# Encoder step on one core: sums of blocks moved behind the next pair's operands, and four waits moved

**Profile.** The page is one execution under the profiler, slowest core; times in us unless marked ns, Lnnn a source line. Parts: engine busy times, 40 slices in busy tenths (PEclk is TensorE's granted clock), DMA queues, the critical chain, the costliest instruction groups (busy, mean ns, idle before and its releaser), DMA issues.

```text
span 2763.6 us, 49111 instructions
## 1 busy us (share of the span) xinstructions
PE 2707.6 (98%) x19010; PEld 1817.0 (66%) x19010; DVE 1594.5 (58%) x3090; ACT 1290.8 (47%) x2469; POOL 315.0 (11%) x303
## 2 busy tenths in 40 slices
PE   8999999999989999999999999999999999999998
PEld 2466666666668887558996666666666666666665
DVE  5956463655546665776787677666677663211112
ACT  4956474746556664114556455445454452211111
POOL 2700000000027897000000000000000000000000
PEclk9999999999999999999999999999999999999999
DMA  8622222122374441556541111111111155223311
GB/s 286 201 92 78 80 76 103 51 79 70 117 199 119 119 187 47 213 215 178 145 124 47 62 62 49 58 62 46 62 62 54 54 203 170 79 92 92 95 43 42
DMA packets 214340, 291.09 MB, mean 105 GB/s; under 512 B 58704, under 2 KB 163152, under 8 KB 209312
## 3 DMA queue, kind: packets, MB, share of 16 engines
q1 hardware_dynamic: 204256, 277.44, 31.6%
q10 hardware_dynamic: 8848, 8.74, 0.9%
q0 software_dynamic: 1072, 2.65, 0.3%
HBM read 201.96 MB, written 89.46 MB: 105 GB/s over the span
## 4 chain that ended last, share of the span: by engine, by line
PE 85%; DVE 4%; ACT 4%; DMA 3%; issue 2%; POOL 1%; SPq 0%; DVEq 0%; ACTq 0%
PE ps L2485 73%; PE ps L2574 4%; PE ps L2561 3%; PE ps L2550 2%; DMA arena<-in_w_mod_rest 2%; POOL arena L879 1%; PE ps L2525 1%; PE ps L2588 1%; ACT arena L1256 1%; PE ps L2414 1%; DVE arena L1983 1%; DVE arena L2061 1%; DMA arena<-in_w_mod 1%; ACT arena L1263 1%; DVE arena L1699 0%
## 5 line engine op out<-in xcount | busy, mean ns | idle before, releaser
L2485 PE MATMUL ps<-arena 128*128 128x352 f16 (+1 forms) x15048 | 2086.3, 300 | 8.4 <-DVE arena L2175 2.4
L2485 PEld LDWEIGHTS ps<-arena 128*128 128x128 f16 x15048 | 1409.8, 97 | 685.3 <-issue 7.3
L2358 DVE SCALAR_TENSOR_TENSOR arena<-ps,arena 128x352 f32<-128x352 f32 (+1 forms) x64 | 29.9, 490 | 355.2 <-PE ps L2485 355.2
L1414 ACT ACTIVATE arena<-ps 128x352 f32<-128x352 f32 x264 | 119.6, 463 | 193.7 <-PE ps L2485 193.7
L1595 ACT ACTIVATE arena<-arena 128x352 f32<-128x352 f32 x48 | 23.8, 496 | 379.2 <-DVE arena L2358 379.2
L2588 PE MATMUL ps<-arena 128*128 128x424 f16 (+1 forms) x960 | 174.1, 343 | 1.9 <-DVE arena L2061 1.3
L2182 DVE SCALAR_TENSOR_TENSOR arena<-arena 128x512 f16<-128x512 f32 x154 | 103.8, 689 | 122.5 <-ACT arena L1378 122.5
L2574 PE MATMUL ps<-arena 128*128 128x64 f32 (+2 forms) x1200 | 148.3, 268 | 0.5 <-DVE arena L2025 0.5
L2588 PEld LDWEIGHTS ps<-arena 128*128 128x128 f16 x960 | 92.6, 97 | 83.0 <-issue 3.0
L1079 ACT ACTIVATE arena<-ps 128x352 f32<-128x352 f32 x192 | 83.0, 462 | 133.7 <-PE ps L2485 133.7
L2574 PEld LDWEIGHTS ps<-arena 128*128 128x128 f32 (+2 forms) x1200 | 142.2, 189 | 2.5 <-issue 0.6
(11 more groups left out here) (208 smaller groups left out, 2585.6 us busy)
## 6 DMA issues: line engine op xcount, KB each, us to landing
arena<-in_w_up SPq DMA_DIRECT2D x44, 512.0 KB, 3.8
ffn_hidden<-arena SPq DMA_DIRECT2D x44, 512.0 KB, 3.3
arena<-ffn_hidden SPq DMA_DIRECT2D x5, 3872.0 KB, 15.2
arena<-gates SPq DMA_DIRECT2D x8, 2112.0 KB, 9.5
arena<-in_w_proj SPq DMA_DIRECT2D x32, 512.0 KB, 4.5
gates<-arena SPq DMA_DIRECT2D x16, 1024.0 KB, 7.9
arena<-in_w_mod_rest SPq DMA_DIRECT2D x32, 512.0 KB, 5.1
arena<-in_w_down SPq DMA_DIRECT2D x7, 1408.0 KB, 6.9
```

The costliest lines, as they stand in the source:

```text
L1414: act.activation(fcp[(0, 1, 2, 0)[i]][q], ps[:, bank_of((0, 2, 3, 4)[i], q), 0:CF], ACT.Copy, scale=CSF)\
L2485: mm = pe.matmul(out, wt[:, k, wp, :], act_t[:, k, hp], start=(first and k == 0 and n == 0), stop=(last and k == K - 1 and n == 2), skip_g ...
```

**Timings so far.**

| | us |
|---|---|
| time, median of 3 runs (2763.64 to 2766.85) | 2764.35 |
| the profiled execution's own time | 2765.4 |
| its span in the profile | 2763.6 |
| TensorE (PE) busy | 2707.6, 98% |
| VectorE (DVE) busy | 1594.5, 58% |
| ScalarE (ACT) busy | 1290.8, 47% |
| GpSimd (POOL) busy | 315.0, 11% |

**Computes.**

```python
def modulate(x, g, shift, scale):
    return rmsnorm(x, g) * (1 + scale[:, None, :]) + shift[:, None, :]
...
            shift, scale, gate = adaln(c, mod_mix_w[l], mod_mix_b[l])
            h = modulate(x, norm_mix_g[l], shift, scale)
            q, k, v, rx, rg, ga, gb = jnp.split(h @ w_in[l], SPLIT_POINTS, axis=-1)
...
                attn, k_new, v_new = mixer_a_prompt(q, k, v, rel_bias_table[l])
...
            shift, scale, gate = adaln(c, mod_ffn_w[l], mod_ffn_b[l])
            h = modulate(x, norm_ffn_g[l], shift, scale)
            up, cf_new = causal_dwconv(h @ ffn_up_w[l], cf_prev, ffn_conv_w[l], ffn_conv_b[l])
```

**Modification.** Four waits move: the load of the row of c is issued earlier, ScalarE's wait for it and the tanh behind it come two units later (and so does the VectorE step that uses them), ScalarE's wait for the stores of the values comes behind two rows of copies, and the ninth pair's scaling is made by ScalarE alone, without GpSimd. In VectorE's stream `block_sums0(p)` moves from the end of pair p to the place behind the A low parts of pair p + 1, ahead of the normalisation of pair p + 2 (or of the sample copies).

```diff
@@ SyncE
             values_and_bias(0)
+            sp.wait_ge(p_filled, p_done(NR - 1, 4, 2))
+            for s in range(2):
+                sp.dma_start(crowv[:, s, :], a["c"][s:s + 1, :].to_broadcast([P, D])).then_inc(crow_loaded, 16)
             sp.wait_ge(p_filled, p_done(NR - 1, 6, 2))
             sp.wait_ge(q_stored, 32 * NJ)
             sp.wait_ge(k_stored, 32 * NJ)
-            for s in range(2):
-                sp.dma_start(crowv[:, s, :], a["c"][s:s + 1, :].to_broadcast([P, D])).then_inc(crow_loaded, 16)
@@ GpSimd
-            for e in range(2 * NP):
+            for e in range(2 * NP - 2):
                 modulate0(e)
@@ ScalarE, modulate0
-                for k in range(4):
+                for k in range(KT if src else 4):
@@ ScalarE, high0
-                    if c in (0, 7):
+                    if c in (0, 7) or p == NP - 1:
                         act.wait_ge(n_mod, 2 * p + h + 1)
@@ ScalarE, before and in the projection rounds
-            for b in range(2):
-                act.wait_ge(v_stored[b], 16 * VST[b])
...
                 for q in range(3):
                     copy(r, 1, q)
+                if r == 0:
+                    for b in range(2):
+                        act.wait_ge(v_stored[b], 16 * VST[b])
@@ ScalarE, attention
-                if g == 4:
+                if g == 6:
                     act.wait_ge(crow_loaded, 64)
                     act.wait_ge(th_stored[0], 32 * KT)
                     act.wait_ge(rnn_stored, 112 * NJ)
-                if 4 <= g < 8:
+                if 6 <= g < 10:
...
@@ VectorE, block_sums0
                 dve.wait_ge(n_mod, 2 * p + 2)
-                dve.wait_ge(n_modp, 2 + 2 * p + 2)
+                if p < NP - 1:
+                    dve.wait_ge(n_modp, 2 + 2 * p + 2)
@@ VectorE, the loop over pairs
                 if p == 0:
                     for t in token_tiles(1):
                         diagonal0(t)
+                if p:
+                    block_sums0(p - 1)
                 if p == NP - 1:
                     sample_columns()
                 else:
                     normed0(2 * p + 2)
                     normed0(2 * p + 3)
...
                 for t in token_tiles(p + 2):
                     diagonal0(t)
-                block_sums0(p)
+            block_sums0(NP - 1)
@@ VectorE, attention
-                if 6 <= g < 10:
+                if 8 <= g < 12:
...
```

More of the change, by code:

```diff
@@ L876, in modulate0 @@
                     pool.wait_ge(coef_ready, 2)
-                x, w, src = xr[e % NX], width0(e // 2), e // (2 * NP - 2)
+                x, w = xr[e % NX], width0(e // 2)
                 for k in range(4, KT):
-                    ins = pool.tensor_scalar(x[:, k, 0:w], x[:, k, 0:w], coefv[:, 0, 0, src, k:k + 1],
-                                             coefv[:, 0, 1, src, k:k + 1], ALU.mult, ALU.add)
+                    ins = pool.tensor_scalar(x[:, k, 0:w], x[:, k, 0:w], coefv[:, 0, 0, 0, k:k + 1],
+                                             coefv[:, 0, 1, 0, k:k + 1], ALU.mult, ALU.add)
                 ins.then_inc(n_modp, 1)
-            for e in range(2 * NP):
+            for e in range(2 * NP - 2):
                 modulate0(e)
@@ L1325, in _ @@
                     act.wait_ge(rnn_stored, 112 * NJ)
-                if 4 <= g < 8:
-                    act.activation(crow_th[:, 512 * (g - 4):512 * (g - 3)], crow[:, 512 * (g - 4):512 * (g - 3)], ACT.Tanh,
+                if 6 <= g < 10:
+                    act.activation(crow_th[:, 512 * (g - 6):512 * (g - 5)], crow[:, 512 * (g - 6):512 * (g - 5)], ACT.Tanh,
                                    scale=0.5).then_inc(crow_sig, 1)
@@ L2106, in _ @@
                     mask(g // NUNIT + 1)
-                if 6 <= g < 10:
-                    part = slice(512 * (g - 6), 512 * (g - 5))
-                    dve.wait_ge(crow_sig, g - 5)
+                if 8 <= g < 12:
+                    part = slice(512 * (g - 8), 512 * (g - 7))
+                    dve.wait_ge(crow_sig, g - 7)
                     dve.scalar_tensor_tensor(crow[:, part], crow_th[:, part], 1.0, crow[:, part], ALU.add, ALU.mult)\
```

**Forecast.** The prediction took a ring through VectorE, GpSimd and ScalarE to bound the operand stage, with TensorE busy nearly throughout behind it. 2764.35 + 17.5 (later projections) - 7.8 (stalls and clock) gave 2774 us, range 2768 to 2780.

**Outcome.** Change in run time: +0.16%.

The change made the kernel slower by a little: 2770.98 us (median of 22 runs, 2766.01 to 2776.34) against 2766.71 us for the kernel before (22 runs, 2760.72 to 2774.30). The ratio is 1.0016 with a 95% interval of 1.0010 to 1.0022, so 4.3 us. Single runs of one kernel scatter by more than that, and they go with the granted clock: of the 22 runs of the changed kernel the six fastest, 2766.01 to 2769.43 us, had a mean clock of 0.994 to 0.996, and the two at 0.991 took 2774.52 and 2776.26 us. The profiled executions have spans of 2763.6 us before and 2769.1 us after, 5.5 us apart.

A forecast was written before the change was run, and what follows sets the result against it.

The forecast's parts named there:

- The ring through GpSimd: Operand stage: loop of VectorE, GpSimd and ScalarE sets the 10.98 us turn; the moved sums add up to 2.84 us.
- What comes back from GpSimd: Operand stage: GpSimd shares its time with less VectorE work, which returns 0.5 us a turn.
- The turns in all: Operand stage: seven turns, each longer by about 1.9 us net, 13 us in all.
- The tail: End of operand stage: 2.7 us for sums ahead of the sample copies, 2 us for ScalarE's scaling and lower clock.
- The stall ahead of the second product: Projections: ScalarE no longer waits for the value stores ahead of the second product, gaining 2.31 us of TensorE.
- The start of attention: Attention's start: the 4.13 us stall mostly vanishes with the row of c loaded earlier; the clock gives some 1.5 us more.
- The strongest way to the other side: Operand stage: unseen slack, or GpSimd near 6.5 us; only 5 us lost, 2761.5 us; faster by over 0.2% given 0.06.

**Why the prediction was right, and where it was not.**

The prediction said 2774 us in a range of 2768 to 2780, and the time was 2770.98 us. The direction was right, and so was its form: a loss in the stage that makes the operands, larger than the gain from the moved waits. It gave 0.79 to a loss of over 0.2% and 0.15 to a change within 0.2%, and the loss was 0.16%; its difference of 9.7 us was measured as 4.3 us in the runs and 5.5 us in the traces.

The main cause of the outcome: the four sums of blocks (2.84 us of VectorE before) now stand where ScalarE waits for them in every pair, so a turn of the operand stage, that is one pair of token tiles, takes 12.46 us and not 10.98, and this outweighs what the moved waits give. ScalarE stands idle 1.04 us a turn for the first sum, and its four high parts of the operands made from the sums (the B group) take 2.56 us and not 2.18, because they come as the sums do (2.17 us in the kernel in which ScalarE's squares were moved ahead of them and the sums were ready). With the move of the sums alone the kernel was 10.4 us slower than before; with the four moved waits alone it was 4.1 us faster.

Point by point:

- **The ring through GpSimd.** The prediction took VectorE's normalisation, GpSimd's scaling, the last high part and the last low part as the ring (a loop of waits that comes back to its start once a turn) that sets a turn, and let the sums lengthen it, because GpSimd waits for the normalisation behind them. This step failed. With half of GpSimd's scaling left out the turn stayed at 12.46 us, and with the normalisation put back ahead of the sums the turn grew to 14.94 us. What binds is ScalarE's stream: the high parts of the B group wait for the sums, and the squares and the scaling of the next pair stand behind them. ScalarE's wait for the first sum was 1.04 us a turn in the change and 3.30 us with the sums behind the normalisation; with the squares moved into that wait the turn fell to 12.04 us. In the kernel before, too, that ring was at most one limit among several: in the turn from 85.84 to 96.82 us TensorE was busy for 10.98 us, ScalarE for 10.92 and VectorE for 10.86, and between 63 and 120 us ScalarE waited for GpSimd once, for 0.40 us. Which of them set the 10.98 us is not shown.
- **What comes back from GpSimd.** The prediction took 0.5 us a turn. The trace shows 2.23 us: GpSimd's piece of eight scalings took 8.01 us with the sums beside it and takes 5.78 us without. This step was mis-sized by a factor of four, and it left GpSimd's ring behind ScalarE's. The distance is small: in the two kernels that shortened ScalarE's turn (half of ScalarE's scaling left out, and the squares moved) the turn stopped at 11.96 and 12.04 us on a wait for GpSimd, whose piece there took 6.80 and 6.89 us. With the 5.78 us of the change the distance may be larger; that was not measured.
- **The turns in all.** Predicted 13 us, for seven turns at 1.9 us; measured 8.07 us over the six turns from GpSimd's second piece to its eighth. A steady turn grew by 1.48 us. The first grew by 0.97 us only, and the seventh was 0.43 us shorter than before up to the normalisation: there ScalarE had waited 1.89 and 1.86 us for GpSimd before the change and does not wait for it now (GpSimd's pieces fell from 6.82 to 3.98 us and from 9.20 to 5.88).
- **The tail.** Predicted 2.7 us for the sums ahead of the sample copies and 2 us for ScalarE's scaling and the lower clock. Measured 1.21 us from GpSimd's eighth piece to the sample's value tile, the seventh turn's 0.43 us less included, and 1.56 us in the tile: it took 6.93 us after 5.63 us of idle time, at a granted clock of 0.77, and 5.37 us before, behind 1.69 us of idle time, at 1.00. The products thus start 10.63 us later; the prediction had 17.5.
- **The stall ahead of the second product.** Predicted 2.3 us of gain, and 2.5 us came (10.63 us of lateness at the first product, 8.15 at the first gate product). The reason was wrong in part: the stall is also absent with the sums moved and its wait left in place, and with the waits moved alone the products had other stalls of 0.89 and 0.59 us in its place. In the changed kernel the late products hide it.
- **The start of attention.** Predicted 5.5 us with the clock's share, measured 5.4 us (8.45 to 3.05 us of lateness). Mechanism and size were right.
- **Not in the prediction:** 2.7 us at the first change of the pair of heads, where the clock fell to half in the trace after and not in the trace before. Without it the traces would differ by about 2.8 us. It belongs to no edit of the change, and whether the unprofiled runs have it is not shown.

Two misses of opposite sign thus stand in the sum: 6.9 us too much loss ahead of the products, 2.7 us of clock left out. That the time came out inside the range, and on the side that was forecast, is in part luck. The prediction's own ring, lengthened by the sums (2.84 us) and shortened by what GpSimd really gets back (2.23 us), grows by 0.6 us a turn and not by 1.9, and with seven turns of that, some 4 us in place of 13, its sum would have come to about 2765 us, no loss at all (an estimate). The kernel still became slower because ScalarE's stream, which the prediction did not have, grew by 1.48 us a turn.

The strongest way to the other side had been that the ring had slack or that GpSimd would fall to near 6.5 us, with 5 us lost and a time of 2761.5 us. GpSimd fell even further, to 5.78 us, and the time still went up, because the path through ScalarE was the longer one.

The speed-up of GpSimd has a plain form in the trace. The instructions of one piece, first in the kernel before, then in the changed one (durations in ns, least, median and most):

```profile
L879 POOL TENSOR_SCALAR arena<-arena x8: 454/942/1914, 85.8 to 92.5; 128x128 f32<-128x128 f32 x8
```

```profile
L880 POOL TENSOR_SCALAR arena<-arena x8: 444/450/1917, 77.0 to 81.9; 128x128 f32<-128x128 f32 x8
```

The same instruction takes 0.45 us undisturbed and up to 1.9 us while VectorE subtracts one SBUF tile from another; where it ran almost alone, in the changed kernel's second piece, all eight took 3.98 us. The Trainium skill, "SBUF — State Buffer", section "SBUF: two separate sides", says that a VectorE instruction with two SBUF inputs and a GpSimd instruction that reads SBUF exclude each other for a whole instruction ("the other fully blocks"). The trace agrees in kind: 2.84 us of sums moved off GpSimd's time give GpSimd 2.23 us back, about four fifths. It shows less than a full block: in the change the eight instructions, an estimate of 3.6 us undisturbed (8 times 0.45), and some 3.5 us of VectorE's low parts beside them add up to some 7 us, and the piece took 5.78.

**What to carry to other kernels.**

When work of one engine is moved between two others, list every stream that waits for its result, not only the one that binds now. Here both GpSimd (through the normalisation) and ScalarE (through the sums) waited behind the new place, and the second was the longer, by about half a microsecond a turn as far as the runs show. An in-order stream that waits for a late result passes the wait on to all that stands behind it, so look there for work that could go first.

When the engines of a stage are all busy for nearly the whole turn (here 10.98, 10.92 and 10.86 of 10.98 us), there is little slack to take a new wait: here ScalarE's new idle time and its slower high parts, 1.42 us, came back almost in full in the turn, which grew by 1.48 us.

And when two-input VectorE work runs beside GpSimd, count its length on GpSimd too: moving it away shortened GpSimd by about four fifths of it here (2.23 us for 2.84), and the bound may change engines.

**What the runs showed of the hardware.**

- The same attention units ran at a granted clock of 1.00 in one kernel and of 0.50 in another, with the same gaps, at the first change of the pair of heads. The six units between the same two points took 9.02 us in the kernel before and 9.03 us with the four waits moved alone, but 11.74 us in the change and 11.17 us with the sums moved alone. Windows with the waits moved alone, then with the sums moved alone:

```profile
857.00:861.00 4.00, 3.35 (x23) 2.30 (x22) 2.50 (x15) 2.58 (x11) 3.81 (x3) 1.00 0.00 0
```

```profile
867.00:871.00 4.00, 4.00 (x22) 2.46 (x20) 2.01 (x14) 1.52 (x8) 3.81 (x3) 0.59 0.02 4
```

  Over all eight traces, the three in which this stretch began at 852.56, 857.38 and 857.97 us kept 1.00, and the five in which it began at 859.67 us or later fell. So a shift of a few microseconds upstream went with a loss of 2 to 3 us in a stretch of small matmuls. What decides it was not tested. The Trainium skill, "TensorE: Matmul & The Clock Gate", section "What's actually happening", calls the throttled state the default, which activity releases; the 1.2 GHz level after TensorE's 4.13 us stall (granted 0.50 from 791 us on in the kernel before) agrees with it, while here the fall came with no longer gap than in the kernel that kept its clock.
- After the attention stall was gone, the clock still fell: 0.54 from 789.4 to 793 us, behind gaps of at most 0.62 us, where the kernel before, with the same gaps, kept 1.00 from 779 to 787 us, up to its stall.
